# Rope's transposes behind a block's scores: PSUM bank 7 in place of bank 3

## Chip, cores, metric

One core of one Trainium2 chip runs the program. The metric is the device time of one execution in microseconds (us); lower is better. The core has a matrix engine (TensorE, PE in the rows; its weight loads are listed apart as PEld), a vector engine (VectorE, DVE), an activation engine (ScalarE, ACT), GpSimd (POOL) and a DMA issuer (SyncE, SP). Each runs its own list of instructions in order, and they wait for each other by counting semaphores. Matrix products and transposes land in PSUM, which is cut into eight banks; here they are `bank[0]` to `bank[7]`, each 128 partitions by 512 float32.

## What is computed

One layer of a hybrid decoder, for a prompt of 1024 tokens and a sample group of 8 times 4 tokens. The input is normalised and projected; three branches (a state-space scan, a dilated sliding-window attention with three head groups, a cross-attention into 256 memory tokens) are computed, gated, summed and projected. The part that matters here is the attention of the prompt:

```python
q = _rope(qkv[:, :, :, 0], pos)
k = _rope(qkv[:, :, :, 1], pos)
v = qkv[:, :, :, 2]
for gi in range(ATT_N_GROUPS):                     # (window, dilation) = (128,1), (512,4), (2048,16)
    o, l = _dilated_prompt(q[:, :, gi], k[:, :, gi], v[:, :, gi], w, d)

def _dilated_prompt(q, k, v, window, dil):         # blocks of 128 queries
    sc = jnp.einsum('brnqhd,brnkhd->brnhqk', qb, kb) * (dh ** -0.5)
    sc = jnp.where(valid, sc, NEG_INF)
    m = jnp.max(sc, axis=-1, keepdims=True)
    p = jnp.exp(sc - m)
    den = jnp.sum(p, axis=-1, keepdims=True)
    o = jnp.einsum('brnhqk,brnkhd->brnqhd', p, vb)
```

## The kernel before

Projections are done in chunks of 256 columns. Each float32 product is made of three passes (lines 2287 to 2289: high times high, low times high, high times low), accumulated over eight slices of the 1024 inputs, so a block of 128 tokens by 256 columns, a step `("tok", n, t)`, is 24 products into `bank[u % 3]`. The splitting of the weights into a high and a low part is a step of its own (`w_hi` on ScalarE, line 1425; `w_lo` on VectorE, line 1753).

A head group has two halves, and a half has one chunk each for q, k and v. For q and k, ScalarE copies the block out of PSUM into `rows` (line 1515), VectorE applies the rotation in place (lines 1820 to 1823, the last one raises `s_rope`), and two to three blocks later a step `("turn", n, t)` transposes the rotated rows: two 128 by 128 transposes on TensorE (line 2419), read out by one VectorE copy into `QT` or `KTt` (line 1841, raises `s_turned`). There are 96 such turns, eight for each of twelve chunks, and two more of the memory keys.

While the chunks of one half are projected, the attention of the half before is computed, one unit `a` (128 queries, 4 heads) after the other, interleaved by `around` and `spread`. A unit is four steps:

- `scores`: four heads' products into banks 3 and 4 (line 2441). VectorE adds the mask and writes `soft`, first out of bank 3 (raises `s_msk3`), then out of bank 4 (raises `s_msk`), both line 1897.
- `softmax`: the maximum on VectorE (1914, 1917) and the exponentials on ScalarE (1579).
- `ptrans`: transposes of the probabilities of the unit before into banks 5 and 6 (2458), copied out by ScalarE (1588, `s_ptA`) and VectorE (1929, `s_ptD`).
- `pv`: products with V into bank 7 (2483), copied out by VectorE (1946, raises `s_o`).

The order of all steps is one list, `sched`, made by `plan`; every engine walks it and issues its part of each step. The turns use bank 3, which the scores use too, so a turn waits for what lies there to be read:

```python
pe.wait_ge(s_rope, roped[("tok", n, t)] + 1)
if scored_before[s]:
    pe.wait_ge(s_msk3, scored_before[s])
if v >= 1:
    pe.wait_ge(s_turned, v)
```

`scored_before[s]` counts the `scores` steps ahead of the turn in the list. Behind a `scores` step stand the `ptrans` of the unit before and then, in many groups, a turn at once: in the third window of a half, `scores 10, ptrans 9, turn (19, 3), tok (19, 6), softmax 10, turn (19, 4), tok (19, 7), pv 9, turn (19, 5)`.

Of the kernel before, what the change touches and what calls it, by code (L numbers as in the profile page):

```python
# [21 lines left out]
P = 128  # L22
# [23 lines left out]
CW = 256  # L46
# [303 lines left out]
def build_program(nc, io, outs):  # L350
    chunks, sched, units, sets, values, part_end = plan()
# [13 lines left out]
    slot_of, slot_stores, turned = {}, [], {}  # L365
    for s in sched:
        if s[0] != "tok":
            continue
        _, n, t = s
        kind, detail = chunks[n][0], chunks[n][1]  # L370
# [66 lines left out]
    with ExitStack() as ctx:  # L437
# [19 lines left out]
        bank = [ctx.enter_context(nc.psum_tensor(f"bank{i}", [P, 512], F32)) for i in range(8)]  # L457
# [16 lines left out]
        rows = sb(stage, "rows", [P, 4, CW])  # L474
# [152 lines left out]
        s_turned = sem("s_turned")  # L627
# [14 lines left out]
        s_o = sem("s_o")  # L642
# [113 lines left out]
                last_of_chunk[s[1]] = s  # L756
        chunk_end = {n: proj[s] + 1 for n, s in last_of_chunk.items()}
        n_norm = 11
        norms_before, turns_before, scored_before, nn, nt, ns = {}, {}, {}, 0, 0, 0
        for s in sched:  # L760
            norms_before[s], turns_before[s], scored_before[s] = nn, nt, ns
            nn += s[0] == "norm_x"
            nt += s[0] == "turn"
            ns += s[0] == "scores"

        v_stores_before, v_stores_total = {}, 0
        for s in sched:
            if s[0] != "tok":
                continue
            kind, detail = chunks[s[1]][0], chunks[s[1]][1]  # L770
# [972 lines left out]
        def _(dve):  # L1743
# [23 lines left out]
            for s in sched:  # L1767
                if s[0] == "norm_v":
                    i = s[1]
# [5 lines left out]
                elif s[0] == "norm_x":  # L1775
                    i = s[1]
# [7 lines left out]
                elif s[0] == "norm_l":  # L1784
                    i = s[1]
                    m = P if i < 10 else NS
                    for q in range(2):
                        dve.wait_ge(s_hhi, 2 * i + q + 1)
                        src = bank[3 + 2 * (i % 2) + q][:, :].rearrange("p (k n) -> p k n", k=4)[:, :, 0:m]
# [3 lines left out]
                elif s[0] in ("low0", "low"):  # L1793
                    n = s[1] if s[0] == "low0" else s[1] + 2
# [12 lines left out]
                elif s[0] == "tok" and chunks[s[1]][0] in ("q", "k"):  # L1807
                    _, n, t = s
# [4 lines left out]
                    at = 3 * NB if t == NB else g * NB + t  # L1813
# [10 lines left out]
                elif s[0] == "turned" or s[0] == "turn" and chunks[s[1]][0] != "mk":  # L1824
                    s = ("turn", s[1], s[2] if s[0] == "turn" else 0)
                    _, n, t = s
                    v = turned[s]
                    kind, detail = chunks[n][0], chunks[n][1]
                    if kind == "mk":
                        src = bank[7][:, :].rearrange("p (t i n) -> p i t n", t=2, i=2)  # L1830
                        dst = KmT[:, 2 * detail:2 * detail + 2, :].rearrange("p i (t n) -> p i t n", t=2)
                    else:
                        src = bank[3][:, 0:CW].rearrange("p (i n) -> p i n", i=2)
                        g, half = detail
                        if t == 0:
                            if (g, half) == (0, 0):
                                qz_stored(dve)
                            dve.wait_ge(s_pv, half_free(g, half))
                        dst = (QT if kind == "q" else KTt)[:, 2 * half:2 * half + 2, P * t:P * t + P]
# [158 lines left out]
                elif s[0] == "skey" and s[1] in key_prod:  # L1998
                    n = s[1]
# [276 lines left out]
        def _(pe):  # L2276
# [51 lines left out]
            for s in sched:  # L2328
# [75 lines left out]
                elif s[0] == "turn":  # L2404
# [4 lines left out]
                    if kind == "mk":  # L2409
                        pe.wait_ge(s_pjev, proj[("tok", n, 1)] + 1)  # L2410
                    else:
                        pe.wait_ge(s_rope, roped[("tok", n, t)] + 1)
                        if scored_before[s]:
                            pe.wait_ge(s_msk3, scored_before[s])
                    if v >= 1:
                        pe.wait_ge(s_turned, v)
                    for i in range(4 if kind == "mk" else 2):
                        at = (c + i // 2) % 4
                        ins = pe.transpose(bank[7 if kind == "mk" else 3][:, P * i:P * i + P], rows[:, at, P * (i % 2):P * (i % 2) + P], ident)  # L2419
                    ins.then_inc(s_turn, 1)  # L2420
                elif s[0] == "scores":
                    a = s[1]
# [37 lines left out]
                elif s[0] == "pv":  # L2460
# [5 lines left out]
                    pe.wait_ge(s_ptD, a + 1)  # L2466
                    if o >= 1:
                        pe.wait_ge(s_o, o)
                    if u[0] == "mem":
                        if a == 0:  # L2470
                            pe.wait_ge(s_cvc, 2)
# [309 lines left out]
```

## Time and profile before

| | us |
|---|---|
| time, median of 3 runs | 2118.82 (2118.43 to 2123.08) |
| the profiled execution, its own time | 2122.49 |
| its span in the trace | 2120.6 |
| TensorE busy | 1978.7 (93%) |
| VectorE busy | 984.6 (46%) |
| ScalarE busy | 763.9 (36%) |
| GpSimd busy | 241.5 (11%) |

The span runs from the first to the last instruction of the program; the execution's own time has 1.9 us around it. The mean granted TensorE clock is 0.966 of full speed. The prompt's attention beside the projections of q, k and v runs from about 478 us to 1090 us of the span, the turns of q and k from 408 us to 995 us.

### The profile page before, as it was taken

Reading aid. Unit: us, or ns where it says so; the run is one execution under the profiler, and the core shown is the slowest. Engines: PE = TensorE matmul, PEld = TensorE weight load, DVE = VectorE, ACT = ScalarE, POOL = GpSimd, SP = SyncE. Lnnn points to the kernel's source line nnn. Section 1 sums busy time; section 2 is a strip of 40 time slices with the busy share of each in tenths; the row PEclk is TensorE's granted clock in tenths of the full one; section 3 lists DMA queues with packets and bytes.
Section 4 is the critical chain, followed back from the end, with each engine's and each line's share of the span. In section 5 each row is a group of like instructions: output and inputs, shape, how many; then the busy total and the mean of one; then the engine's idle time right before and its main releaser. Section 6 shows DMA issues by size and latency. Waiting matters only on the chain.

```text
span 2120.6 us, 34809 instructions
## 1 busy us (share of the span) xinstructions
PE 1978.7 (93%) x14301; PEld 1887.0 (89%) x14301; DVE 984.6 (46%) x1941; ACT 763.9 (36%) x1642; POOL 241.5 (11%) x358
## 2 busy tenths in 40 slices
PE   5999999999979999999999899999999859969997
PEld 5899999999979999999999898769999759969997
DVE  5313676535465353534236676103454545454423
ACT  5223354223343333323555322215566532132202
POOL 1001111100001010111111200001121111100000
PEclk9999999999999999999999999999999869989999
DMA  6211332311101111122246675683455536454422
GB/s 216 90 42 52 93 92 82 93 46 48 40 30 51 54 49 57 61 64 83 68 147 220 224 255 163 228 281 124 150 160 176 202 102 191 166 181 137 144 83 105
DMA packets 171742, 257.18 MB, mean 121 GB/s; under 512 B 20229, under 2 KB 115269, under 8 KB 171557
## 3 DMA queue, kind: packets, MB, share of 16 engines
q1 hardware_dynamic: 149328, 187.97, 28.1%
q0 software_dynamic: 22256, 66.98, 9.3%
q8 instruction: 114, 1.87, 0.4%
q14 instruction: 44, 0.36, 0.1%
HBM read 188.13 MB, written 66.76 MB: 120 GB/s over the span
## 4 chain that ended last, share of the span: by engine, by line
PE 76%; DVE 8%; ACT 6%; DMA 5%; issue 3%; SPq 0%; DVEq 0%; POOL 0%; ACTq 0%; POOLq 0%
PE bank L2287 19%; PE bank L2288 19%; PE bank L2289 19%; PE bank L2483 2%; DVE w_lo L1753 2%; PE bank L2698 2%; PE bank L2458 2%; DMA acc<-acc_T 2%; PE bank L2441 1%; PE bank L2587 1%; PE bank L2419 1%; ACT soft L1579 1%; PE bank L2742 1%; PE bank L2520 1%; DMA sums<-sum_T 1%
## 5 line engine op out<-in xcount | busy, mean ns | idle before, releaser
L2287 PE MATMUL bank<-w_hi,hT_hi 128*128 128x256 f32 (+1 forms) x1848 | 535.7, 290 | 1.4 <-issue 1.4
L2288 PE MATMUL bank<-w_lo,hT_hi 128*128 128x256 f32 (+1 forms) x1848 | 523.8, 283 | 0.0
L2289 PE MATMUL bank<-w_hi,hT_lo 128*128 128x256 f32 (+1 forms) x1848 | 522.9, 283 | 0.0
L2287 PE MATMUL bank<-hT_hi,w_hi 128*128 128x352 f32 x1344 | 450.8, 335 | 6.3 <-DVE acc L2134 5.6
L2289 PE MATMUL bank<-hT_hi,w_lo 128*128 128x352 f32 x1344 | 438.9, 327 | 0.0
L2288 PE MATMUL bank<-hT_lo,w_hi 128*128 128x352 f32 x1344 | 438.2, 326 | 0.0
L2287 PEld LDWEIGHTS bank<-w_hi,hT_hi 128*128 128x128 f32 (+1 forms) x1848 | 348.7, 189 | 3.2 <-issue 1.6
L2289 PEld LDWEIGHTS bank<-w_hi,hT_lo 128*128 128x128 f32 (+1 forms) x1848 | 349.6, 189 | 0.6
L2288 PEld LDWEIGHTS bank<-w_lo,hT_hi 128*128 128x128 f32 (+1 forms) x1848 | 348.7, 189 | 1.3
L2287 PEld LDWEIGHTS bank<-hT_hi,w_hi 128*128 128x128 f32 x1344 | 257.7, 192 | 20.1 <-issue 8.4
L2288 PEld LDWEIGHTS bank<-hT_lo,w_hi 128*128 128x128 f32 x1344 | 258.5, 192 | 0.5
L2289 PEld LDWEIGHTS bank<-hT_hi,w_lo 128*128 128x128 f32 x1344 | 256.7, 191 | 0.0
L1753 DVE TENSOR_TENSOR w_lo<-w_raw,w_hi 128x2048 fp32r<-128x2048 f32 x64 | 146.4, 2287 | 199.6 <-ACT w_hi L1425 199.5
L1515 ACT ACTIVATE rows<-bank 128x256 f32<-128x256 f32 (+2 forms) x172 | 65.2, 379 | 329.5 <-PE bank L2289 285.5
L1425 ACT ACTIVATE w_hi<-w_raw 128x2048 fp32r<-128x2048 f32 x64 | 122.1, 1908 | 77.6 <-PE bank L2289 48.9
L1579 ACT ACTIVATE soft<-soft,nmax 128x256 f32<-128x256 f32 (+1 forms) x224 | 100.0, 448 | 80.2 <-DVE nmax L1917 79.9
L1549 ACT ACTIVATE fstage<-bank 128x256 f32<-128x256 f32 (+5 forms) x168 | 56.5, 459 | 142.6 <-PE bank L2289 142.4
L1820 DVE TENSOR_TENSOR small<-rows,con 128x32 f32<-128x32 f32 (+1 forms) x108 | 20.5, 190 | 187.6 <-ACT rows L1515 187.3
L1897 DVE TENSOR_TENSOR soft<-bank,con 128x256 f32<-128x256 f32 (+1 forms) x96 | 47.7, 537 | 51.3 <-PE bank L2441 51.2
L2483 PE MATMUL bank<-V,softT 128*128 128x64 f32 x560 | 67.7, 270 | 0.8 <-issue 0.8
L2483 PEld LDWEIGHTS bank<-V,softT 128*128 128x128 f32 x560 | 66.6, 192 | 1.0 <-issue 1.0
L1946 DVE COPY obuf<-bank 128x256 f32<-128x256 f32 x48 | 20.2, 421 | 99.3 <-PE bank L2483 99.3
(423 smaller groups left out, 2926.1 us busy)
## 6 DMA issues: line engine op xcount, KB each, us to landing
w_raw<-in_w_in SPq DMA_DIRECT2D x96, 512.0 KB, 5.0
kvring<-in_cache_win_kv SPq DMA_DIRECT2D x98, 256.0 KB, 4.7
feat_T<-fstage POOLq DMA_DIRECT2D x40, 528.0 KB, 4.0
fstage<-feat_T SPq DMA_DIRECT2D x16, 528.0 KB, 4.6
xc<-feat_T SPq DMA_DIRECT2D x8, 1024.0 KB, 5.8
sums<-sum_T SPq DMA_DIRECT2D x32, 256.0 KB, 4.5
o_rows<-obuf POOLq DMA_DIRECT2D x48, 132.0 KB, 2.0
mo<-o_rows SPq DMA_DIRECT2D x24, 264.0 KB, 3.6
```

The lines of the kernel that those rows point to most:

```text
L1425: act.activation(w_hi[:, n % 2, :, :], w_raw[:, :, :], ACT.Copy).then_inc(s_whi, 1)
L1515: act.activation(dst, psum, func).then_inc(s_pjev, 1)
L1549: ins = act.activation(dst[:, to], psum[:, c0:c1], func)
L1579: ins = act.activation(soft[:, a % 2, h, 0:w], soft[:, a % 2, h, 0:w], ACT.Exp, bias=nmax[:, a % 2, h:h + 1], scale=scale, accum_out=total)
L1753: dve.tensor_tensor(w_lo[:, n % 2, :, :], w_raw[:, :, :], w_hi[:, n % 2, :, :].bitcast(F32), ALU.subtract).then_inc(s_wlo, 1)
L1897: ins = dve.tensor_tensor(dst, src, con[:, c0:c0 + w].unsqueeze(1).broadcast_to([P, 2, w]), ALU.add)
L2287: pe.matmul(out, xh(k), wh(k), start=(k == 0), stop=False)
L2288: pe.matmul(out, xh(k), wl(k), start=False, stop=False)
L2289: ins = pe.matmul(out, xl(k), wh(k), start=False, stop=(k == nk - 1))
L2458: ins = pe.transpose(bank[5 + h // 2][:, c0:c0 + P], soft[:, a % 2, h, P * k:P * k + P], ident)
L2483: ins = pe.matmul(bank[7][:, HD * h:HD * h + HD], softT[:, a % 2, h, k, :], V[:, b0 + k, c0:c0 + HD], start=(k == 0), stop=(k == kb - 1))
L2698: ins = pe.matmul(bank[5 if h < 8 else 7][0:m, SP * (h % 8):SP * (h % 8) + SP], Lm_of(c, h // 4)[:, h % 4, :], xdt[0:m, SP * h:SP * h + SP ...
```

## The change

The plan stays as it is, and so does each engine's order of instructions. A table `turn_bank` gives each turn its bank: 7, if the last step among `scores`, `tok` and `softmax` ahead of it is a `scores`, else 3. 25 of the 96 turns of q and k go to bank 7: two or three in each of the ten q and k chunks that run beside attention units (0 and 3 of a q chunk; 0, 3 and 6 of a k chunk). The two turns of the memory keys were in bank 7 already.

A turn in bank 7 no longer waits for `s_msk3`. It waits for `s_o` to reach `values_before[s]`, the number of `pv` steps ahead of it, because those land in bank 7. And each `pv` waits, beside its three or four other semaphores, for `s_turned` to reach `turns_in_7[s]`, the number of the last turn of bank 7 ahead of it. VectorE's copy reads the bank that the table names.

```diff
+        turn_bank, values_before, turns_in_7, nv, n7, behind_scores = {}, {}, {}, 0, 0, False
         for s in sched:
             norms_before[s], turns_before[s], scored_before[s] = nn, nt, ns
...
+            values_before[s], turns_in_7[s] = nv, n7
+            nv += s[0] == "pv"
+            if s[0] in ("scores", "tok", "softmax"):
+                behind_scores = s[0] == "scores"
+            if s[0] == "turn":
+                turn_bank[s] = 7 if behind_scores or chunks[s[1]][0] == "mk" else 3
+                if turn_bank[s] == 7:
+                    n7 = turned[s] + 1
...
-                        src = bank[3][:, 0:CW].rearrange("p (i n) -> p i n", i=2)
+                        src = bank[turn_bank[s]][:, 0:CW].rearrange("p (i n) -> p i n", i=2)
...
                         pe.wait_ge(s_rope, roped[("tok", n, t)] + 1)
-                        if scored_before[s]:
+                        if turn_bank[s] == 7:
+                            pe.wait_ge(s_o, values_before[s])
+                        elif scored_before[s]:
                             pe.wait_ge(s_msk3, scored_before[s])
...
-                        ins = pe.transpose(bank[7 if kind == "mk" else 3][:, P * i:P * i + P], rows[:, at, P * (i % 2):P * (i % 2) + P], ident)
+                        ins = pe.transpose(bank[turn_bank[s]][:, P * i:P * i + P], rows[:, at, P * (i % 2):P * (i % 2) + P], ident)
...
                     if o >= 1:
                         pe.wait_ge(s_o, o)
+                    if turns_in_7[s]:
+                        pe.wait_ge(s_turned, turns_in_7[s])
```

On TensorE, around unit 10, these are the instructions of the kernel before (`KT`, `QT` are the transposed keys and queries, `con` holds the identity, the projections between are left out):

```order
L2441 MATMUL bank3<-KT,QT 128x128
L2441 MATMUL bank4<-KT,QT 128x128
L2458 MATMUL bank5<-con,soft 128x128 [waits s_ptD,s_ptA,s_exp]
L2458 MATMUL bank5<-con,soft 128x128 x3
L2458 MATMUL bank6<-con,soft 128x128 x4
L2419 MATMUL bank3<-con,rows 128x128 [waits s_turned,s_msk3,s_rope]
L2419 MATMUL bank3<-con,rows 128x128
...
L2483 MATMUL bank7<-V,softT 128x64 [waits s_o,s_ptD,s_ptA]
L2483 MATMUL bank7<-V,softT 128x64 x7
```

and these of the changed kernel:

```order
L2452 MATMUL bank3<-KT,QT 128x128
L2452 MATMUL bank4<-KT,QT 128x128
L2469 MATMUL bank5<-con,soft 128x128 [waits s_ptD,s_ptA,s_exp]
L2469 MATMUL bank5<-con,soft 128x128 x3
L2469 MATMUL bank6<-con,soft 128x128 x4
L2430 MATMUL bank7<-con,rows 128x128 [waits s_turned,s_o,s_rope]
L2430 MATMUL bank7<-con,rows 128x128
...
L2496 MATMUL bank7<-V,softT 128x64 [waits s_o,s_turned,s_ptD,s_ptA]
L2496 MATMUL bank7<-V,softT 128x64 x7
```

Nothing moved; the bank of the turn and the semaphores of the turn and of `pv` differ. Lines of the changed kernel lie some 10 to 13 further down.

## Rows read from the trace of the kernel before

**Rows 1.** The page: busy time, share and instructions of each engine; granted clock in tenths, 40 slices.
```profile
PE 1978.7 (93%) x14301; PEld 1887.0 (89%) x14301; DVE 984.6 (46%) x1941; ACT 763.9 (36%) x1642; POOL 241.5 (11%) x358
PEclk9999999999999999999999999999999869989999
```

**Rows 2.** Who waited for whom, weight loads, 486 to 1000 us: total, times, longest.
```profile
PEld bank L2419 <- DVE rows L1823: 15.8, 14, 2.2
PEld bank L2458 <- issue: 7.0, 21, 0.3
PEld bank L2441 <- issue: 4.1, 14, 1.0
PEld bank L2313 <- issue: 3.5, 1, 3.5
PEld bank L2419 <- issue: 3.0, 7, 0.6
```

**Rows 3.** Groups by line, the turns, 486 to 1000 us: count, busy, mean ns, idle before.
```profile
L2419 PE MATMUL bank<-con,rows 128*128 128x128 f32 x160 | 31.6, 279 | 14.4 <-DVE rows L1823 12.1 <-issue 2.4
L2419 PEld LDWEIGHTS bank<-con,rows 128*128 128x128 f32 x160 | 18.9, 150 | 19.0 <-DVE rows L1823 15.8 <-issue 3.0
```

**Rows 4.** Timeline of weight loads around turn (19, 3): start, us, engine line, idle before.
```profile
500.80 0.47 PEld L2458 LDWEIGHTS bank<-con,soft 128*128 128x128 f32 x4
502.57 0.20 PEld L2419 LDWEIGHTS bank<-con,rows 128*128 128x128 f32 x2 [1.30 <-DVE rows L1823]
...
505.61 0.24 PEld L2419 LDWEIGHTS bank<-con,rows 128*128 128x128 f32 x2
...
508.55 0.19 PEld L2289 LDWEIGHTS bank<-w_hi,hT_lo 128*128 128x128 f32 x1
508.67 0.42 PEld L2483 LDWEIGHTS bank<-V,softT 128*128 128x128 f32 x3
```

**Rows 5.** Timeline of VectorE over the same stretch.
```profile
498.23 0.42 DVE L1946 COPY obuf<-bank 128x256 f32<-128x256 f32 x1
498.57 0.41 DVE L1841 COPY QT<-bank 128x256 f32<-128x256 f32 x1
498.90 2.28 DVE L1753 TENSOR_TENSOR w_lo<-w_raw,w_hi 128x2048 fp32r<-128x2048 f32 x1
501.10 0.18 DVE L1820 TENSOR_TENSOR small<-rows,con 128x32 f32<-128x32 f32 x1
...
501.68 0.22 DVE L1823 TENSOR_TENSOR rows<-rows,small 128x64 f32<-128x64 f32 x1
501.82 1.28 DVE L1897 TENSOR_TENSOR soft<-bank,con 128x512 f32<-128x512 f32 x2
503.02 0.68 DVE L1929 COPY softT<-bank 128x512 f32<-128x512 f32 x1
503.62 0.41 DVE L1841 COPY QT<-bank 128x256 f32<-128x256 f32 x1
506.41 0.19 DVE L1820 TENSOR_TENSOR small<-rows,con 128x32 f32<-128x32 f32 x1 [2.38 <-ACT rows L1515]
```

**Rows 6.** VectorE again, cut at 502.3 us, so that bank 3's mask stands alone.
```profile
501.82 0.68 DVE L1897 TENSOR_TENSOR soft<-bank,con 128x512 f32<-128x512 f32 x1
```

**Rows 7.** The first and the last moved turn, weight loads and VectorE.
```profile
488.39 1.28 DVE L1897 TENSOR_TENSOR soft<-bank,con 128x512 f32<-128x512 f32 x2
489.15 0.20 PEld L2419 LDWEIGHTS bank<-con,rows 128*128 128x128 f32 x2 [0.59 <-issue]
...
991.45 0.74 DVE L1897 TENSOR_TENSOR soft<-bank,con 128x256 f32<-128x256 f32 x2
991.93 0.20 PEld L2419 LDWEIGHTS bank<-con,rows 128*128 128x128 f32 x2 [0.73 <-DVE rows L1823]
```

**Rows 8.** Turn (26, 6), timeline of weight loads and of VectorE.
```profile
783.10 0.80 PEld L2458 LDWEIGHTS bank<-con,soft 128*128 128x128 f32 x7
783.87 0.25 PEld L2419 LDWEIGHTS bank<-con,rows 128*128 128x128 f32 x2
...
783.15 0.76 DVE L1897 TENSOR_TENSOR soft<-bank,con 128x256 f32<-128x256 f32 x2 [0.18 <-PE bank L2441]
```

**Rows 9.** Turn (26, 0), timeline of weight loads and of VectorE.
```profile
759.20 0.20 PEld L2419 LDWEIGHTS bank<-con,rows 128*128 128x128 f32 x2 [1.47 <-DVE rows L1823]
762.23 0.25 PEld L2419 LDWEIGHTS bank<-con,rows 128*128 128x128 f32 x2
...
759.98 0.41 DVE L1841 COPY KT<-bank 128x256 f32<-128x256 f32 x1
763.01 0.19 DVE L1820 TENSOR_TENSOR small<-rows,con 128x32 f32<-128x32 f32 x1 [2.62 <-ACT rows L1515]
```

**Rows 10.** TensorE around turn (22, 0), timeline.
```profile
607.46 0.66 PE L2458 MATMUL bank<-con,soft 128*128 128x128 f32 x4 [2.11 <-ACT soft L1579]
610.13 0.66 PE L2419 MATMUL bank<-con,rows 128*128 128x128 f32 x2 [2.01 <-DVE rows L1823]
```

**Rows 11.** Windows there: busy time (instructions) of PE, PEld, DVE, ACT, POOL, PEclk, DMA.
```profile
608.60:615.40 6.80, 5.27 (x25) 5.30 (x26) 2.63 (x8) 0.00 (x0) 0.00 (x0) 0.50 0.01 4
615.40:618.50 3.10, 3.10 (x28) 3.10 (x27) 2.12 (x7) 0.42 (x2) 0.00 (x0) 0.99 0.00 0
```

**Rows 12.** TensorE's sequencer at `pv`'s wait (line 2468): duration ns min/median/max.
```profile
L2468 PEldq EVENT_SEMAPHORE  x55: 51/51/3062, 242.4 to 1087.9; - x55
```

**Rows 13.** Who waited for whom, 1060 to 1460 us, where the caches are loaded.
```profile
PEld bank L2587 <- DMA kvring<-in_cache_win_kv: 9.0, 12, 1.9
SPq L1093 <- DVE w_lo L1753: 687.2, 22, 59.6
SPq L1152 <- DVE softT L2005: 73.2, 60, 5.9
SPq L1152 <- PE bank L2587: 56.0, 29, 14.0
```

## The prediction

> **What bounds the kernel.** The page comes first: TensorE is busy 93% of the span, no other engine half of it, and the granted clock is at nine tenths or more in all but three of 40 slices [rows 1]. Time is won only where TensorE stands still or runs at half clock. So the second view is who waited for whom in the stretch that the change touches, asked for the weight loads, since the ends of the products are modelled. Two rows belong to the turns (line 2419): 15.8 us in 14 waits and 3.0 us in 7, more than any other line of TensorE loses there [rows 2]. The groups by line say the same: 19.0 us of idle time before the turns' weight loads, 14.4 us before their products [rows 3].
>
> The waits' releaser is named as the rotation (line 1823), and that name has to be tested before anything is built on it, because the change leaves the wait for the rotation and takes away another. The timelines settle it. At turn (19, 3) the `ptrans` loads run from 500.80 us, four in 0.47 us, and the turn's first load starts at 502.57 [rows 4]. The rotation that VectorE finishes just before, at 501.68 + 0.22 = 501.90 [rows 5], is that of block (19, 5), the block projected ahead of the scores; the turn needs block (19, 3), rotated two blocks earlier. The mask out of bank 3 starts at 501.82 and takes 0.68 [rows 6]: it ends at 502.50, and the turn starts 0.07 us later. That is the semaphore `s_msk3`. I looked at all 25 moved turns in this way. At 23 the turn starts 0.07 us behind the end of bank 3's mask; the first and the last of them are shown: 488.39 + 0.68 = 489.07 against 489.15, and 991.45 + 0.41 = 991.86 against 991.93 (0.41 being one mask of the narrow form, of which two make the 0.74) [rows 7]. At the other two, (26, 6) and (29, 6), nothing waits: the loads of `ptrans` and of the turn are one unbroken sequence [rows 8]. The turns that stay in bank 3 stand behind a `tok` or a `pv` and have no wait of this kind: the next one starts at 505.61 without idle time [rows 4].
>
> The trace also shows why the mask is late. VectorE takes the splitting of a weight chunk (2.28 us), the rotation of a block, and only then the mask [rows 5]. It is idle time of 1.30 us at (19, 3), 1.47 at (26, 0), 0.59 and 0.73 at the first and the last, and the longest is 2.2 us [rows 2, 4, 7, 9].
>
> **What is removed.** The wait for `s_msk3` at 25 turns. Its cost is bounded by the two rows of the group view: 14.4 us from the products' side, whose modelled ends overlap the gap, and 19.0 us from the loads' side [rows 3]. The load's row still counts a little short: loads of `ptrans` start 0.11 us apart and last 0.14 (four in 0.47) [rows 4], so each of 21 waits is 0.03 us longer than its idle time: 19.0 + 0.6 = 19.6 us. Loads are issued, not modelled, so I take 19.6.
>
> **What the turn waits for now.** Three things, each with its margin at (19, 3), where TensorE would issue the turn at 500.80 + 4 x 0.11 = 501.24, 1.33 us earlier. `s_o` for unit 8: VectorE's copy ends at 498.23 + 0.42 = 498.65, a margin of 2.6 us. `s_turned` for the turn before: 498.57 + 0.41 = 498.98, 2.3 us [rows 5]. `s_rope` for block 3: some 7 us. None binds. The smallest margin of `s_o` over all 25 is 1.7 us, at the last turn.
>
> **What the next steps meet.** VectorE isn't made faster: it still reads bank 3, bank 4, `ptrans`'s bank, and then the turn, at 503.62. The turn after that needs this copy: it ends at 504.03, and TensorE, 1.33 us ahead, is there at 505.61 - 1.33 = 504.28 [rows 4, 5]. The margin is 0.25 us, the smallest of all; at (26, 0), with 1.50 us won, it is 762.23 - 1.50 - 760.39 = 0.34 [rows 9]. The semaphore takes 0.07, so neither waits, but nothing much is to spare. VectorE then idles until ScalarE has emptied the next block, 2.38 us at one and 2.62 us at the other [rows 5, 9]: that is where it catches up, and since this idle time is ended by a block that TensorE delivers earlier, the whole round moves, not only TensorE's part.
>
> **What is added.** One more semaphore at each `pv`. The value waited for is old: the copy of the turn ends at 504.03, `pv` begins at 508.67 [rows 4, 5]. The wait itself is a record of TensorE's sequencer of 0.051 us, 55 of them now [rows 12]; one more for each of 56 `pv` would be 2.9 us if they lay on the path. They don't: `pv`'s first load follows the one before by 508.67 - 508.55 = 0.12 us, the usual step, although two or three semaphores are waited for there already [rows 4]. The Trainium skill (Perfetto Trace Analysis, Identifying Dependency Chains) says that an instruction with waits on several engines may have extra EventSemaphore instructions put ahead of it; by that page alone the 2.9 us would come off the gain. I take 0, since the sequencer runs ahead of the loads, and keep 2.9 as a bound.
>
> **The clock.** Around one moved turn TensorE's granted clock is low: 608.6 to 615.4 us at 0.50 (1.2 of 2.4 GHz) [rows 11]. It comes behind two stops, 2.11 us before `ptrans` for the exponentials, and 2.01 us before turn (22, 0) [rows 10]. The second is the one removed. If the low stretch stays as long, TensorE starts the turn at 607.46 + 4 x 0.11 = 607.9 and wins (608.6 - 607.9) + (610.1 - 608.6) / 2 = 1.5 us at this turn in place of 2.2; if it vanishes, the 5.3 us of work in it [rows 11] shrink to 2.7 as well and the turn is worth 4.9. I keep 2.2, so the sum stands, with -0.7 and +2.7 as bounds. The Trainium skill (TensorE: Matmul & The Clock Gate, What's actually happening) has it that the throttled state is the default and activity lifts it; by that page the higher end is nearer, which no row here can decide, as the clock had fallen before the second stop was half over.
>
> **What comes behind.** The gain must pass the stage from 1060 to 1460 us, where caches are loaded. TensorE's loads wait 9.0 us there for `kvring`, but the queue that issues these loads waits itself, for VectorE's copies (73.2 us), for TensorE (56.0 us), and for the split of the weights before (687.2 us) [rows 13]. None of it is tied to the clock on the wall; all of it moves forward with the engines. So I expect the 19.6 us to reach the end.
>
> **The sum.** -19.6 (waits) + 0 (semaphores at `pv`) + 0 (clock) = -19.6 us, against the profiled execution's own 2122.5: 2102.9. That execution is 3.7 us above the median of 2118.8; the waits come from the order of the steps and are in every execution, so I put the same difference on the median: 2099.2.
>
> **Rivals.**
> *Given back* (0.10): the wait returns, as a wait for VectorE's copy at the next turn, where margins of 0.25 to 0.35 us decide, or as a longer wait for `kvring` in the cache stage. For it: those margins, and 9.0 us of waits there. Against it: VectorE's idle 2.4 to 2.6 us, and the queue's own waits. Half the gain lost gives 2118.8 - 9.8 = 2109.
> *Nothing changes* (0.04): the profile's name is right, the rotation releases the turn, and the wait for it stays: 2118.8. Against it: 0.07 us behind the mask 23 times of 23.
> *Slower* (0.03): bank 7 becomes the late one. The turn now waits for `pv`'s copy; if that copy came later than now, by the 2.28 us of a splitting and more, `pv`, copy, turn, copy and the next `pv` would wait for each other in a ring through bank 7. The margins are 1.7 to 2.6 us. It decides where the copy is late by its margin and 0.8 us more (19.6 / 25, what an average turn gains); 1 us past the margin at all 25 gives 2118.8 + 25 - 19.6 = 2124. Against it: the copy stands ahead of the splitting in VectorE's order, 498.23 against 498.90 [rows 5].
> *The forecast* (0.83): all waits gone, 16.7 (all 2.9 us of the semaphores paid) to 22.3 us (clock stretch gone) faster, 2096.5 to 2102.1 by the median; the executions before differ by 4.7 us among themselves, which I allow upward by half.
>
> **Numbers.** The forecast with its spread covers 2095 to 2104.5. To leave out no more than two in ten the range takes in the nearer half of *given back*, up to 2107. The measurement tells about 0.2% (4.2 us) from no change; half of a gain given back is still beyond it. Faster: 0.83 + 0.10 = 0.93. Same 0.04, slower 0.03.
>
> **What would show it.** In the changed kernel's waits the rows of the turns (now line 2430) against VectorE should be all but gone: idle time before the turns' loads 19.0 us before, under 2 us after. The turn's load should follow `ptrans`'s last by 0.11 us at each of the 25. VectorE's copy of a moved turn should start at the same distance behind the mask as now, and further behind the turn itself, at (19, 3) 2.4 us. The stretch from the first turn at 489 us to the last at 992 us should shorten by some 19.6 us, and the span with it. If the stretch shortens and the span doesn't, the loss is in the cache stage. I am wrong if the turns' waits reappear under another line of TensorE within the same round, above all at the turn that follows.

## The result, and the profile after

| | us |
|---|---|
| the changed kernel, median of 6 runs | 2112.27 (2108.88 to 2115.14) |
| the kernel before, median of 6 runs on the same occasion | 2121.61 (2118.43 to 2126.14) |
| ratio | 0.995, 95% interval 0.9936 to 0.9964 |
| profiled execution of the changed kernel, its own time | 2112.42 |
| its span; mean granted clock | 2110.6; 0.965 |

The change makes the kernel faster, but on this occasion by about half of what was forecast: 2112.3 where 2099.2 was predicted, and above the range of 2095 to 2107. The profiled pair differs by 2122.49 - 2112.42 = 10.1 us, not by 19.6.

The page after, to be held against [rows 1]: busy time as good as unchanged, and a row of granted clocks whose dips lie elsewhere.

```profile
PE 1979.0 (94%) x14301; PEld 1892.0 (90%) x14301; DVE 985.8 (47%) x1941; ACT 765.1 (36%) x1642; POOL 242.0 (11%) x358
PEclk9999999999999999999999999998999879989999
```

Who waited for whom, weight loads of the changed kernel, 480 to 980 us (total, times, longest), the answer to [rows 2]:

```profile
PEld bank L2469 <- issue: 7.0, 21, 0.3
PEld bank L2452 <- issue: 4.1, 14, 1.0
PEld bank L2322 <- issue: 3.5, 1, 3.5
PEld bank L2322 <- ACT hT_hi L1571: 2.8, 3, 1.1
PEld bank L2469 <- ACT soft L1588: 2.5, 1, 2.5
```

And the group of the turns' loads there (count, busy, mean ns, idle time before), the answer to [rows 3]:

```profile
L2430 PEld LDWEIGHTS bank<-con,rows 128*128 128x128 f32 x160 | 20.1, 150 | 0.0
```

Line 2430 has left the list of waits; the waits of the other lines stand as they were (7.0, 4.1 and 3.5 us in both), and the idle time before the turns' loads has gone from 19.0 to 0.0 us. Turn (19, 3), weight loads and then VectorE, beside [rows 4] and [rows 5]:

```profile
500.30 0.86 PEld L2469 LDWEIGHTS bank<-con,soft 128*128 128x128 f32 x8 [0.33 <-issue]
501.12 0.25 PEld L2430 LDWEIGHTS bank<-con,rows 128*128 128x128 f32 x2
504.19 0.25 PEld L2430 LDWEIGHTS bank<-con,rows 128*128 128x128 f32 x2
```

```profile
498.80 2.28 DVE L1762 TENSOR_TENSOR w_lo<-w_raw,w_hi 128x2048 fp32r<-128x2048 f32 x1
501.72 1.28 DVE L1906 TENSOR_TENSOR soft<-bank,con 128x512 f32<-128x512 f32 x2
502.92 0.68 DVE L1938 COPY softT<-bank 128x512 f32<-128x512 f32 x1
503.52 0.42 DVE L1850 COPY QT<-bank 128x256 f32<-128x256 f32 x1
```

The turn starts at 501.12, right behind the last load of `ptrans` and 0.60 us before VectorE even begins the mask. VectorE takes the mask, the probabilities and the turn at the same distances from each other as before (1.20 and 1.80 us behind the mask's start); its copy now starts 2.40 us behind the turn's first load. The next turn starts at 504.19, 0.25 us behind the end of that copy (503.52 + 0.42 = 503.94), and has no idle time in its row.

Where did half of the gain go? I cut the span at the same instructions in both traces: the stretch from the load that starts at 476.2 us before (476.7 after) to the one at 1003.2 (984.0), which holds all 25 moved turns, and what lies behind it. Columns: the window, its length, busy time (instructions) of PE, PEld, DVE, ACT, POOL, granted clock, DMA share and GB/s. Before:

```profile
476.20:1003.20 527.00, 503.31 (x4203) 481.04 (x4201) 252.37 (x711) 180.27 (x510) 54.31 (x99) 0.99 0.16 52
1736.90:1801.10 64.20, 57.85 (x422) 54.32 (x422) 37.56 (x75) 15.49 (x38) 10.99 (x10) 0.95 0.57 176
1801.10:1911.20 110.10, 93.85 (x583) 90.14 (x581) 55.46 (x107) 30.13 (x34) 8.15 (x11) 0.89 0.51 172
1003.20:2120.60 1117.40, 1027.04 (x7104) 966.55 (x7102) 506.32 (x851) 413.73 (x823) 129.45 (x172) 0.95 0.51 167
```

After:

```profile
476.70:984.00 507.30, 498.17 (x4203) 480.75 (x4200) 252.56 (x711) 180.68 (x510) 54.48 (x99) 0.99 0.17 54
1722.20:1791.00 68.80, 61.62 (x422) 57.85 (x422) 37.55 (x75) 15.52 (x38) 11.01 (x10) 0.90 0.54 166
1791.00:1903.80 112.80, 95.66 (x583) 91.95 (x582) 56.94 (x107) 30.07 (x34) 8.16 (x11) 0.88 0.51 170
984.00:2110.60 1126.60, 1033.70 (x7104) 973.06 (x7102) 507.15 (x851) 414.23 (x823) 129.67 (x172) 0.94 0.51 166
```

The stretch of the turns is 527.0 - 507.3 = 19.7 us shorter, in this pair of traces the forecast to 0.1 us. What lies behind it holds the same instructions and takes 1126.6 - 1117.4 = 9.2 us more. (The two starts differ by 0.5 us, so the spans differ by 10.0.) Two pieces of it, the stretch of 64.2 us and the next, account for 4.6 + 2.7 of these, and in both the granted clock is lower. The first, closer. Before, then after, the windows around the same loads; the load that starts at 1752.8 us after starts at 1767.2 before:

```profile
1762.40:1767.40 5.00, 4.27 (x37) 3.90 (x38) 3.77 (x7) 4.86 (x20) 0.54 (x1) 1.00 0.67 198
1767.50:1777.50 10.00, 9.78 (x87) 9.12 (x86) 5.17 (x9) 3.28 (x5) 0.60 (x1) 1.00 0.58 179
```

```profile
1747.60:1752.60 5.00, 3.23 (x32) 2.85 (x31) 2.74 (x7) 4.56 (x18) 0.00 (x0) 1.00 0.65 205
1752.60:1762.80 10.20, 10.20 (x57) 9.58 (x56) 4.18 (x10) 0.80 (x4) 0.00 (x0) 0.50 0.25 74
```

Before, TensorE goes through 87 products in 10 us at full clock. After, the clock is granted at 0.50 (1.2 of 2.4 GHz) for 10.2 us, TensorE is busy all of it and does 57. Ahead of the fall TensorE was busy for 3.23 of 5.0 us, in the execution before for 4.27. The same loads on both sides, the changed kernel's first (min/median/max ns, first and last start):

```profile
L2711 PEld LDWEIGHTS bank<-xdt,Lm x32: 123/172/173, 1754.4 to 1757.6; 32*32 32x32 f32 x32
```

```profile
L2698 PEld LDWEIGHTS bank<-xdt,Lm x32: 101/105/105, 1768.4 to 1770.1; 32*32 32x32 f32 x32
```

To weigh the whole of it I use one measure below, the **half-clock loss**: half of the time between neighbouring weight loads that lie in stretches of granted clock 0.5 (gaps over 0.7 us left out), which is what they would save if they took half as long at full clock. Behind the turns it is 35.6 us before and 42.0 after, 6.4 of the 9.2 us. The question for the experiments is therefore whether the changed kernel brings these stretches about, or whether the same program has them in one execution and not in the next.

### The profile page after: what moved, and what is told of

Its sections match the earlier page's. It is cut to its first block, busy times and chain, and to the rows that moved or that the text cites. A ratio compares the mean times of both kernels' runs of the same rounds, so it can differ in the third digit from the quotient of the medians.

```text
span 2110.6 us, 34859 instructions
## 1 busy us (share of the span) xinstructions
PE 1979.0 (94%) x14301; PEld 1892.0 (90%) x14301; DVE 985.8 (47%) x1941; ACT 765.1 (36%) x1642; POOL 242.0 (11%) x358
## 4 chain that ended last, share of the span: by engine, by line
PE 85%; DVE 5%; ACT 4%; DMA 3%; issue 2%; SPq 0%; POOL 0%; DVEq 0%; ACTq 0%; POOLq 0%
PE bank L2296 21%; PE bank L2297 21%; PE bank L2298 21%; PE bank L2496 3%; PE bank L2469 2%; PE bank L2452 2%; PE bank L2711 2%; PE bank L2600 1%; PE bank L2430 1%; DVE w_lo L1762 1%; PE bank L2755 1%; PE bank L2533 1%; DMA sums<-sum_T 1%; PE bank L2395 1%; PE bank L2394 1%
```

## The experiments

The texts on record put a letter to each theory. **A**: the stretches at half clock behind 1003 us come and go by chance, or with the moment at which that part of the program starts, and the change itself gives nothing back. **B**: the changed kernel pays a cost of its own there. Of A there are two kinds: **A1**, chance from one execution to the next, and **A2**, the moment of start decides.

**Shifting what comes behind (a_pad4, a_pad8, a_pad12, a_pad16, b_pad4).** The last turn of the attention's stretch repeats its own two transposes 4, 8, 12 or 16 times, which moves all that follows back by 0.9, 1.7, 2.6 or 3.5 us and changes nothing else; b_pad4 does it with the kernel before. In the changed kernel (here 8 times):

```diff
-                    for i in range(4 if kind == "mk" else 2):
+                    for i in [0, 1] * (8 if s == ("turn", 32, 7) else 0) + list(range(4 if kind == "mk" else 2)):
```

> The changed kernel with the two transposes of the very last turn, (32, 7), issued eight times more (16 transposes at 0.11 us: a delay of 1.7 us in TensorE's list at 975 us, nothing else changed, same result). In the two traces the stretch of the turns became 19.65 us shorter, as forecast, and 9.2 us were lost later, most of it in stretches of TensorE at half clock. Theory A (what lies behind 1080 us runs shorter or longer depending on the moment at which it begins, through where the granted clock falls): the time is not 2112.3 + 1.7, it may lie anywhere from 2104 to 2117. Theory B (the changed kernel has a cost of its own behind the turns): 2114.0, within 1.5.

> The same with twelve repeats, a delay of 2.6 us. Theory A: between 2104 and 2117; if the late stages here meet the clock as they did in the kernel before, 2121.6 - 19.6 + 2.6 = 2104.6, faster than the changed kernel although it does more. Theory B: 2112.3 + 2.6 = 2114.9, within 1.5.

> The same with sixteen repeats, a delay of 3.5 us. Theory A: between 2105 and 2118, and no straight line through the four delays 0, 1.7, 2.6, 3.5. Theory B: 2112.3 + 3.5 = 2115.8, within 1.5, and the four times on one line of slope 1.

> The kernel before with the transposes of the last turn issued four times more, a delay of 0.9 us. Theory A: the late stages of the kernel before can lose as well when they begin at another moment: up to 2121.6 + 0.9 + 9 = 2131. Theory B: only the changed kernel loses: 2122.5, no difference that can be measured.

Measured on one occasion and one chip, beside 17 runs of the kernel before at 2124.4: a_pad8 2108.01 (2096.23 to 2113.11), ratio 0.9919 (0.9897 to 0.9942); a_pad12 2109.67 (2103.47 to 2117.19), 0.9935 (0.9912 to 0.9958); a_pad16 2104.22 (2100.33 to 2109.09), 0.991 (0.9894 to 0.9926); b_pad4 2124.76, 1.0002 (0.9992 to 1.0012). The stretch of the turns is 508.0, 508.9 and 509.7 us long: the added transposes on top of 506.3, the length in a_rep's trace below (the first trace's 507.3 was 1 us longer). The whole did not grow with them: 3.5 us of added work gave a lower time than 1.7 and 2.6 us did. B, which wants a constant sum plus the pad, is missed by 6.0 us at a_pad8, 5.2 at a_pad12 and 11.6 at a_pad16; A's range is missed by 0.8 us at a_pad16. b_pad4 decides nothing: A allowed anything up to 2131, B no difference, and none was found. And a_pad12 alone falls into two groups: 2103.5, 2104.4 and 2105.1 us at a mean granted clock of 0.968 to 0.969, and 2114.2, 2116.6 and 2117.2 at 0.963 to 0.964. One program, two times some 12 us apart, told apart by the clock. Its profiled execution is the one of 2117.2; windows as above, the piece that took 68.8 us after and 64.2 before, and all behind the turns:

```profile
1726.30:1795.10 68.80, 61.61 (x421) 57.83 (x421) 37.55 (x75) 15.47 (x38) 10.99 (x10) 0.90 0.54 166
984.50:2115.40 1130.90, 1037.03 (x7104) 976.16 (x7102) 506.78 (x851) 413.33 (x823) 129.31 (x172) 0.94 0.51 165
```

**The same program once more (a_rep), and with 4 repeats (a_pad4).** The edit of a_rep is none: it is the changed kernel, on another occasion.

> The changed kernel once more, unchanged, beside the kernel before on one chip. The delayed ones stood at 0.9919, 0.9935 and 0.9910 of the kernel before, below the 0.995 of the changed kernel, although they do more; their single executions spread over 9 to 17 us and go with the granted clock. Theory A1 (each execution meets the clock by chance, and the six first executions of the changed kernel met it badly): ratio 0.991 to 0.993, spread over 8 us. Theory A2 (the moment at which the late stages begin decides, the same in every execution): 0.995 again, within 0.001, a narrow spread.

> The changed kernel with four repeats of the last turn's transposes, a delay of 0.9 us. Theory A1: as the changed kernel in the same call, within 2 us. Theory A2: anywhere from 2104 to 2116, apart from the changed kernel by more than 3 us either way.

Measured: a_rep 2101.14 us (2099.74 to 2108.52), ratio 0.9901 (0.9883 to 0.9919) to 2124.55 of the kernel before; a_pad4 2101.1 (2097.08 to 2103.59), 0.9894 (0.9876 to 0.9912). With nothing edited, the changed kernel has gone from 0.995 to 0.990, and the two intervals don't touch. A2 wanted 0.995 again, since nothing had moved the start, and a_pad4 more than 3 us apart from a_rep; they are 0.04 us apart, and the six executions of a_rep differ by 8.8 us among themselves. A2 falls, and with it B. A1 had 0.991 to 0.993, so a_rep came out a little lower than even A1 said. The windows of a_rep: the turns, the piece, all behind:

```profile
477.50:983.70 506.20, 497.65 (x4203) 480.01 (x4200) 252.66 (x711) 180.06 (x510) 54.32 (x99) 0.99 0.17 54
1718.70:1785.10 66.40, 59.72 (x421) 56.20 (x420) 37.51 (x75) 15.46 (x38) 10.99 (x10) 0.92 0.55 172
983.70:2102.40 1118.70, 1026.03 (x7104) 965.38 (x7102) 506.37 (x851) 413.33 (x823) 129.33 (x172) 0.95 0.51 167
```

**Filling the gaps ahead of the fall (a_warm, b_warm).** 34, 10 and 12 transposes of the identity go into the bank of the next projection, in front of three steps of the state-space scan where TensorE otherwise stands still. The outputs don't change.

```diff
+            extra = {('ssd', 7, 4): 34, ('ssd', 7, 6): 10, ('ssd', 8, 2): 12}
...
+                if s in extra:
...
+                    for _ in range(extra[s]):
+                        pe.transpose(bank[u % 3][:, 0:P], ident, ident)
```

> The changed kernel with transposes of the identity into the bank of the next projection (which overwrites it) while TensorE waits in the last blocks of the state-space scan: 34 ahead of the second state product of block 7 (a stop of 4.7 us at 1724 us), 10 ahead of its output's transposes (1.5 us), 12 in front of the sample block's decays (1.9 us). In four of the traces so far a stretch at half clock of 10.2 us follows there and the stage is 4.7 us longer than where it is missing. If the clock is the cause, that stretch is gone in each execution, the time is 3 to 6 us below the changed kernel on the mean and the spread smaller. If VectorE or the loads make the stage long, no change, or up to 1 us slower for the added transposes.

> The kernel before with the same added transposes. Its trace has no such stretch at half clock (6.8 us at 1742 us instead), so by the clock theory it wins at most 1 to 3 us: ratio 0.9985 to 1.0. If the added transposes themselves cost, up to 1.0005.

Measured: a_warm 2101.73 (2100.43 to 2107.34), ratio 0.9903 (0.9887 to 0.9919); b_warm 2122.76, 0.9993 (0.9982 to 1.0004). b_warm is inside its range. In a_warm's trace the piece takes 62.6 us at clock 1.00, less than in any other shown here, although it holds 56 loads more:

```profile
1719.70:1782.30 62.60, 61.47 (x478) 58.40 (x478) 37.67 (x75) 15.57 (x38) 10.99 (x10) 1.00 0.59 183
983.60:2099.80 1116.20, 1031.24 (x7160) 970.08 (x7158) 506.65 (x851) 413.46 (x823) 129.34 (x172) 0.95 0.51 168
```

So in this trace the piece has no half clock left. That the filling did it isn't shown: the stretch of 10.2 us stands there in after, a_pad8 and a_pad12 (three traces at that time, not four) and later in both halves of the change, but it is missing without any filling in a_rep, which has 3.4 us there, in a_rep2, a_rep3, a_rep4, a_pad4 and a_pad16, and in all four traces of the kernel before. The time expected for the whole, some 3 to 6 us below a_rep, did not come: 2101.7 against 2101.1. The piece is one of several places where the clock falls, and as a remedy this edit is worth nothing that six runs can show.

**More executions (a_rep2, b_rep, a_rep3, a_rep4).** No edit in any of them: a_rep2, a_rep3 and a_rep4 are the changed kernel, b_rep is the kernel before.

> The changed kernel unchanged, on another occasion. So far the same program gave 2112.3 (0.995 of the kernel before) and 2101.1 (0.9901). Stretch of the turns 506.3 to 507.4 us long in the trace, as in the two before. If what differs between the occasions lies behind it in the clock, the time is anywhere from 2100 to 2113 and the sum of what TensorE loses at half clock behind 1080 us goes with it: about 33 us near 2101, about 42 near 2111. If the first result is the true size, 2112 again.

> The kernel before, unchanged, as if it were a change. Ratio 1.000, within 0.0015. Its stretch of the turns 526 to 527 us.

> The changed kernel unchanged once more. Three occasions gave 0.9950, 0.9901 and 0.9899 of the kernel before. If the first was a draw of six unlucky executions: 0.990 to 0.992 here. If one occasion in a few sits high as a whole: 0.990 or 0.995, and the same for the next label, which runs on the same chip.

> The same program a second time in the same call. By chance from execution to execution it may differ from the one before by 2 to 4 us in the median; if the chip or the occasion decides, the two agree within 1.5 us.

Measured (a_rep3 and a_rep4 are one occasion and one chip):

| run | changed kernel, median (range), 6 runs each | before, median | ratio (95%) |
|---|---|---|---|
| after | 2112.27 (2108.88 to 2115.14) | 2121.61 | 0.995 (0.9936 to 0.9964) |
| a_rep | 2101.14 (2099.74 to 2108.52) | 2124.55 | 0.9901 (0.9883 to 0.9919) |
| a_rep2 | 2103.07 (2097.22 to 2117.7) | 2124.63 | 0.9899 (0.9871 to 0.9926) |
| a_rep3 | 2107.66 (2102.34 to 2112.05) | 2125.27 | 0.9913 (0.9893 to 0.9933) |
| a_rep4 | 2107.22 (2099.25 to 2114.84) | 2125.27 | 0.9914 (0.989 to 0.994) |

b_rep gave 2125.55 (2118.74 to 2130.11), 1.0003 (0.999 to 1.0017), as expected. a_rep2 fell near a_rep, with the loss that it was to have near 2101 (32.5 us, below), and not at 2112; a_rep3 fell where "six unlucky executions" wanted it. The medians of a_rep3 and a_rep4 are 0.4 us apart, which is what was to be seen if the chip or the occasion decides; but with a standard deviation of 5.6 us between executions two such medians are within 1.5 us of each other about three times in ten by chance (an estimate from that deviation), so this decides nothing.

The five rows together are 30 executions of one program: mean 2106.7, median 2106.6, lowest 2097.2, highest 2117.7. The 74 executions of the kernel before that ran beside all the kernels here have a mean and median of 2124.4 and 2124.5, from 2118.4 to 2133.5. The means differ by 17.8 us, with a standard error of 1.1 if all executions are taken as independent and of 2.7 if each of the four occasions counts once (9.6, 21.6, 20.7 and 18.2 us). By either the forecast's 19.6 us is within two standard errors.

The traces say the same about the part behind the turns. a_rep4, windows as above, and then around the place where the first trace fell to half clock (its load at 1751.45 us starts at 1746.71 here):

```profile
477.90:984.30 506.40, 498.20 (x4203) 480.39 (x4202) 252.54 (x711) 180.40 (x510) 54.33 (x99) 0.99 0.17 54
1717.40:1781.80 64.40, 56.96 (x421) 53.61 (x420) 37.47 (x75) 15.49 (x38) 10.99 (x10) 0.97 0.57 177
984.30:2097.50 1113.20, 1021.71 (x7104) 962.34 (x7102) 505.69 (x851) 413.94 (x823) 129.34 (x172) 0.95 0.52 168
1742.90:1747.90 5.00, 3.24 (x32) 2.86 (x31) 2.76 (x7) 4.60 (x18) 0.00 (x0) 1.00 0.63 187
1747.90:1758.10 10.20, 9.96 (x88) 9.29 (x87) 5.22 (x11) 3.64 (x7) 0.60 (x1) 1.00 0.50 147
```

This is the same program as in the first trace, at the same instructions. In the 5 us ahead TensorE is busy for 3.24 us, as it was there (3.23); here the clock stays at 1.00 and 88 products pass in 10.2 us, there it fell to 0.50 and 57 did. So the stop ahead of the fall doesn't decide by itself.

b_rep, the turns and all behind:

```profile
476.70:1002.80 526.10, 503.40 (x4203) 481.35 (x4201) 252.61 (x711) 180.26 (x510) 54.45 (x99) 0.99 0.16 52
1002.80:2128.10 1125.30, 1028.98 (x7104) 969.63 (x7102) 506.02 (x851) 413.67 (x823) 129.68 (x172) 0.94 0.51 166
```

Behind the turns the changed kernel takes 1126.6 us in the first trace and 1113.2 in a_rep4's; the kernel before takes 1117.4 in the first and 1125.3 in b_rep's. The pair a_rep4 and b_rep would have "shown" that the change wins another 12 us there. The half-clock loss behind the turns is 42.0 (after), 33.6, 32.5, 35.0 and 29.6 us (a_rep to a_rep4) for the one program, 35.6 and 37.9 for the other. Over the 14 traces that hold the whole change or none of it, the part from some 100 instructions behind the turns on takes 1106.0 us on average in the four of the kernel before (before, b_rep, b_pad4, b_warm; loss 35.5) and 1104.6 in the ten of the changed kernel and its edits (loss 35.0). Time and loss go together, with a correlation of 0.9 and some 1.1 us of time for 1 us of loss (these over all 16 traces). The difference of 1.4 us between the two averages has a standard error of 2.4 us: that half of the gain is given back there (9.8 us) is out, a loss of 2 or 3 us would not have been seen.

**The two halves of the change (a_only_q, a_only_k).** Only the turns of the q chunks, or only those of the k chunks, go to bank 7:

```diff
-                turn_bank[s] = 7 if behind_scores or chunks[s[1]][0] == "mk" else 3
+                turn_bank[s] = 7 if behind_scores and chunks[s[1]][0] == "k" or chunks[s[1]][0] == "mk" else 3
```

> Only the ten moved turns of the q chunks go to bank 7, the fifteen of the k chunks stay in bank 3. The waits ahead of these ten add up to 11.3 us in the trace of the kernel before: stretch of the turns 527.0 - 11.3 = 515.7 us, within 1; time 0.9947 of the kernel before, within 0.002. If the gain isn't the sum of its waits (a wait taken away comes back at the next turn), less.

> Only the fifteen moved turns of the k chunks go to bank 7. Their waits add up to 8.4 us: stretch of the turns 518.6 us, within 1; time 0.9960, within 0.002. The two parts together then give the whole 19.7 us.

Measured: a_only_q 2111.72 (2108.99 to 2118.78), ratio 0.9937 (0.9916 to 0.9958); a_only_k 2117.05 (2111.13 to 2124.31), 0.9963 (0.9947 to 0.9978). Their stretches of the turns, and the turns' loads with the idle time that is left, a_only_q first:

```profile
474.40:988.60 514.20, 499.95 (x4203) 479.80 (x4202) 252.67 (x711) 180.14 (x510) 54.34 (x99) 0.99 0.17 53
...
L2430 PEld LDWEIGHTS bank<-con,rows 128*128 128x128 f32 x160 | 19.3, 149 | 8.5 <-DVE rows L1832 6.5 <-issue 1.6
```

```profile
479.30:998.20 518.90, 500.79 (x4203) 481.18 (x4202) 252.89 (x711) 180.10 (x510) 54.34 (x99) 0.99 0.16 53
...
L2430 PEld LDWEIGHTS bank<-con,rows 128*128 128x128 f32 x160 | 19.6, 150 | 11.1 <-DVE rows L1832 9.3 <-issue 1.8
```

From 527.0 us, the q turns alone win 12.8 and the k turns alone 8.1; 12.8 + 8.1 = 20.9, against 19.7 to 20.8 for the whole change in its traces (b_rep's 526.1 as the base takes 0.9 us off each). The q half was expected at 515.7 within 1 and came at 514.2, a miss by 1.5 us, of which some 1 us goes with half-clock loss in the stretch (about 4 us before, 3 with the q half, 4 with the k half); the k half came within 0.3 of its figure. Both times are inside their ranges. The waits that stay are those of the turns that stay: 8.5 + 11.1 = 19.6 us of idle time, where [rows 3] have 19.0 for all. Each half of the change removes the waits of its own turns and leaves the others'.

## Why the prediction was wrong

The mechanism in the stretch of the turns was right. What failed is the way from there to the whole: *What comes behind* let "the 19.6 us reach the end" with nothing added for the time behind the turns, and *The sum* and *Numbers* put this on a base and a spread of three executions. The first pair of traces has 9.2 us more behind the turns, 6.4 of them half-clock loss; there one and the same program differs by 13.4 us from trace to trace. Against the kernel before on the same occasion (2121.6) the forecast would have been 2102.0. So of the first miss of 13.1 us, 2.8 are the base and 10.3 are this.

Point by point, by its own steps.

**What bounds the kernel, and what is removed.** Right. The name in the profile (the rotation) was wrong and the semaphore read from the timelines (`s_msk3`) was right: with that wait alone taken away, the 19.0 us of idle time before the turns' loads are 0.0, and the stretch is shorter by 19.7 us where 19.6 were forecast. Taking the loads' side of [rows 3] and not the products' side (14.4) was right as well. The agreement to 0.1 us is luck, though. Over all traces, with the time of added transposes taken off, the stretch is 526.1 to 527.0 us long in the four of the kernel before and 506.2 to 507.3 in the ten of the changed one, 19.8 us apart on average, and its half-clock loss goes from some 4.5 to 3.1. So some 1.4 us are clock, put at 0 in the sum, and some 18.4 are left for the waits, put at 19.6; the 0.6 us that the prediction added to the idle time of 19.0 can't be seen.

**What the turn waits for now, what the next steps meet.** Right but for one turn. The margin behind the copy at (19, 3) is 0.25 us as worked out; it held. But it is not "the smallest of all": behind (22, 0), the turn with the longest wait, there is no margin left. In the two traces that have a low clock there, the first and a_rep3's, it doesn't show; in a_rep, a_rep2, a_rep4 and the five runs with added transposes the next turn waits for VectorE's copy out of bank 7, the sign that the prediction named for being wrong. It costs 0.3 us before the product and 0.4 before the load, once (a_rep4):

```profile
610.57 0.41 PE L2430 MATMUL bank<-con,rows 128*128 128x128 f32 x2 [0.26 <-DVE QT L1850]
```

**What is added.** Right with 0, wrong had I paid 2.9. TensorE's sequencer does have the new records, one at nearly every `pv` (55 in [rows 12], 49 + 56 now; line 2479 waits for `s_o`, 2481 for `s_turned`), and the loads don't notice:

```profile
L2481 PEldq EVENT_SEMAPHORE  x56: 51/51/2962, 219.2 to 1068.8; - x56
L2479 PEldq EVENT_SEMAPHORE  x49: 51/51/51, 242.9 to 1068.7; - x49
...
507.14 0.19 PEld L2298 LDWEIGHTS bank<-w_hi,hT_lo 128*128 128x128 f32 x1
507.26 1.87 PEld L2496 LDWEIGHTS bank<-V,softT 128*128 128x128 f32 x16
```

`pv`'s first load still follows the one before it by 0.12 us. What the Trainium skill (Perfetto Trace Analysis, Identifying Dependency Chains) says of extra EventSemaphore instructions is what these records show; no price of theirs shows on the loads here. That this is because the sequencer runs ahead is the prediction's reading; no run tests it.

**The clock, at the one place looked at.** Between the bounds that I gave. At turn (22, 0) the low stretch neither stayed nor vanished; it starts 2.9 us earlier and is 3.4 us long in place of 6.8 [rows 11]:

```profile
605.70:609.10 3.40, 3.40 (x18) 3.40 (x17) 3.10 (x11) 0.39 (x1) 0.00 (x0) 0.50 0.02 7
609.10:615.90 6.80, 6.80 (x61) 6.80 (x60) 2.68 (x10) 2.74 (x10) 0.00 (x0) 1.00 0.00 0
```

The half-clock loss between the two cuts goes from 4.0 to 3.4 us: 0.6 us, where I had allowed -0.7 and +2.7. In the other traces it is clearer: at this turn the low stretch is gone in eight of the ten of the changed kernel and 3.4 us long in two, while the four of the kernel before have 6.8 us once and 3.4 three times.

**What comes behind.** Right about the caches: TensorE's waits for `kvring` are 7.8 us (9.0 in [rows 13]), not longer.

```profile
PEld bank L2600 <- DMA kvring<-in_cache_win_kv: 7.8, 11, 1.7
```

"So I expect the 19.6 us to reach the end" holds for the mean of many executions, 17.8 with a standard error of 1 to 3 us. It doesn't hold for a pair of traces or for six runs, and this is the step that failed, since behind the turns one and the same program differs by 13.4 us from trace to trace (1113.2 to 1126.6).

**The sum.** The waits and the clock in it are 1 us off each, with opposite signs; what shifted the forecast is the base. "I put the same difference on the median" took 2118.8, the median of three runs, for the level of the kernel before. Its 74 executions have 2124.5, 5.7 us higher, and the profiled execution that I set aside as 3.7 us too high, 2122.5, was nearer. From 2124.5 the same -19.6 gives 2104.9, and the 30 executions of the changed kernel have a median of 2106.6.

**Numbers.** The range was too narrow for the same reason. "The executions before differ by 4.7 us among themselves, which I allow upward by half" made the range for what is a spread of 20.5 us (2097.2 to 2117.7). The clock was weighed at the turn that the change touches and nowhere else, although [rows 1] show the dips in the slices of the last third, which the change doesn't touch: they were taken for a constant, and they are what differs. The range of 2095 to 2107 holds 15 of the 30 executions.

Against all executions pooled the miss of the first comparison splits up like this: 2112.3 - 2099.2 = 13.1 us, of which 5.7 are the base, 1.7 the difference between 19.6 and what the pooled medians have (2106.6 against 2104.9), and 5.7 what the first six executions lie above the median of all thirty (2112.3 against 2106.6).

**The rivals.** *Given back* named 2109, near to what came, but its mechanism, a wait for VectorE's copy at the next turn or for `kvring`, is there for 0.4 us at most and in the first trace not at all. *Nothing changes* and *slower* are out by the same rows.

**What stays open.** That the first occasion was an ordinary draw isn't shown. All six of its executions lie above the mean of the thirty, 6.7 us above that of the other 24 with a standard error of 2.3, and its difference of 9.6 us is the smallest of four. A share that belongs to the chip or the occasion is likely by these numbers; what is shown is only that it doesn't belong to the program. Nor is it shown what starts a low stretch in one execution and not in the next. The stop just ahead of it is the same in the first trace and in a_rep4; what further back differs, DMA timings among it, was not isolated. The 10.2 us at 1752 us stand in three of the nine traces that hold the whole change (a_warm left out) and in none of four of the kernel before; so few traces can't tell whether the change makes that one place more likely. What they do tell is the sum behind the turns, 1104.6 against 1106.0 us.

## What to carry to other kernels

Waits read from the timelines, load by load, were forecast to about 1 us out of 19.6; the time of the whole was missed by 13, because everything behind them was taken for constant, on a base of three runs and with the spread of the same three. Before putting a gain on a total, read in the row of granted clocks how much of the span runs at half clock in stages that the change doesn't touch, and let the range hold that as a quantity that differs between executions: here 30 to 46 us were lost to it behind the turns, which is 16 us of spread in traces of nearly equal programs. And before a missing gain is explained, the same program should be run again: a stretch cut at the same instructions (527.0 to 507.3 us) shows the effect of the change, where one pair of totals doesn't.

## What the runs showed of the hardware that was not expected

The mean granted clock and the time of an execution go together closely: over the 30 executions of the changed kernel the correlation is -0.87, with 2.5 us less time for each 0.001 of clock. The Trainium skill (TensorE: Matmul & The Clock Gate, What's actually happening) calls the ramp at a kernel's start run-variable. These traces show the like in the middle of a program: between the same instructions of the changed kernel the clock is 0.50 for 10.2 us in the first trace and 1.00 in a_rep4. The Trainium skill prices the ramp at less than 1% of a typical span; the 16 us of spread between traces here are 0.8% of it, which is small for a kernel and large for this change.

TensorE can be busy for the whole of a window and get through far fewer products: 57 in 10.2 us at clock 0.50 against 88 at 1.00, from the same instruction on. The busy share alone doesn't show this, and it is higher at half clock.

The load of `ptrans` behind the score products starts with an idle time of 0.33 us that nothing releases. It is there at nearly each of them, 7.0 us in 21 such waits in [rows 2] and again 7.0 us in 21 in the changed kernel. The score products use 64 rows of the array (64*128 in their group, below), the transposes 128*128; that this change of shape is the cause was not tried.

```profile
L2452 PE MATMUL bank<-KT,QT 64*128 64x256 f32 (+1 forms) x312 | 37.1, 356 | 1.5 <-DVE KT L1850 1.5
```
